# Gating stage: v normalised and half the token mix done inside the last u blocks, waits moved to their uses, feed-forward counts opened first

## The edit

In the gating stage:

- `token_mix(band)` becomes a function. Bands 0 to 3 are issued in the last u block ahead of its rows k = 3 to 6, bands 4 to 7 in the output product ahead of f = 2. The output product waits for four bands gated (`y_ready`) and then for each low part at its own f.
- ScalarE squares v between the high parts of the second u block. VectorE takes the moments, normalises v in four passes between the low parts, and gates bands 0 to 3 before it takes the last u block out of PSUM. ScalarE makes the high parts of the first y bands between those of the output weights.
- The wait for the bias b_v gets a semaphore of its own; that for the two layer-norm rows moves to the normalisation. The order of loads stays. At the opening four turned parts of x come ahead of the first weights, and the first low part of block 1 comes before the root of the mean square.

In the feed-forward stages the two opening counts (`relu_done`, `h_low`) are raised first on their engines.

```diff
--- before.py
+++ after.py
@@ -1488,7 +1488,8 @@
         def out_raw(f):
             return raw[f // 4 % 2][:, (f % 4) * D:(f % 4 + 1) * D]
 
-        rows_in, b_s_in, ws_in, masked = (sem(n) for n in ("g_rows_in", "b_s_in", "ws_in", "ws_masked"))
+        b_v_in, rows_in, b_s_in, ws_in, masked = (sem(n) for n in (
+            "g_b_v_in", "g_rows_in", "b_s_in", "ws_in", "ws_masked"))
         w_high, w_used = sem("g_w_high"), sem("g_w_used")
         w_low = [sem(f"g_w_low_{by}") for by in ("dve", "pool")]
         v_biased, v_gelu, v_centred, v_square, v_ready = (sem(n) for n in (
@@ -1511,7 +1512,7 @@
                         sp.dma_start(raw[j % 2].rearrange("p (k n) -> p k n", k=KC),
                                      w_in[:, :, col_of[j]:col_of[j] + BANK]).then_inc(w_raw[j], 16)
                     if j == 1:
-                        sp.dma_start(b_v[:, :], rows_to_all(c.row("b_v"))).then_inc(rows_in, 16)
+                        sp.dma_start(b_v[:, :], rows_to_all(c.row("b_v"))).then_inc(b_v_in, 16)
                         sp.dma_start(ln_g[:, :], rows_to_all(c.row("ln_g"))).then_inc(rows_in, 16)
                         sp.dma_start(ln_b[:, :], rows_to_all(c.row("ln_b"))).then_inc(rows_in, 16)
                         sp.dma_start(w_sT[:, :, :].rearrange("p g i -> p (g i)"), d["w_sT"]).then_inc(ws_in, 16)
@@ -1525,6 +1526,17 @@
 
             @block.tensor
             def _(pe):
+                def token_mix(band):
+                    pe.wait_ge(masked, 1)
+                    pe.wait_ge(v_ready, TC)
+                    pe.wait_ge(u_scaled, FB * (3 if band < 4 else 4))
+                    for g in (2 * band, 2 * band + 1):
+                        for tc in range(TC):
+                            at = (g % 2) * T + tc * P
+                            ins = nc.tensor.matmul(c.banks[:, band, at:at + P], v_t[:, tc, g * P:(g + 1) * P],
+                                                   w_sT[:, g, :], start=True, stop=True)
+                    ins.then_inc(s_done, 1)
+
                 turn.pe_turn(pe)
                 for j in range(NB):
                     if j == 2:
@@ -1553,6 +1565,8 @@
                     else:
                         pe.wait_ge(u_scaled, FB * (j - NB - 1))
                     for k in range(KC):
+                        if j == 2 * NB - 1 and k >= 3 and k < 7:
+                            token_mix(k - 3)
                         pe.wait_ge(w_low[k % 2], (KC * j + k) // 2 + 1)
                         for f in range(FB):
                             for n, (a, b) in enumerate(THREE):
@@ -1560,21 +1574,13 @@
                                     c.banks[:, (j % 2) * FB + f, 0:T], w_part[a][:, k, f * P:(f + 1) * P],
                                     x_part[b][:, k, :], start=k == 0 and n == 0, stop=k == KC - 1 and n == 2)
                         ins.then_inc(w_used, 1)
-                pe.wait_ge(masked, 1)
-                pe.wait_ge(v_ready, TC)
-                for g in range(GROUPS):
-                    if g % 2 == 0:
-                        pe.wait_ge(u_scaled, FK // 2 + g // 2 + 1)
-                    for tc in range(TC):
-                        at = (g % 2) * T + tc * P
-                        ins = nc.tensor.matmul(c.banks[:, g // 2, at:at + P], v_t[:, tc, g * P:(g + 1) * P],
-                                               w_sT[:, g, :], start=True, stop=True)
-                    if g % 2:
-                        ins.then_inc(s_done, 1)
-                pe.wait_ge(y_low, TC * 2)
                 for f in range(FK):
+                    if f == 2:
+                        for band in range(4, 8):
+                            token_mix(band)
                     pe.wait_ge(w_low[f % 2], (OUT0 + f) // 2 + 1)
-                    pe.wait_ge(y_low, max(f // 2 + 1, TC * 2))
+                    pe.wait_ge(y_ready, 2 * TC)
+                    pe.wait_ge(y_low, f // 2 + 1)
                     for tc in range(TC):
                         for n, (a, b) in enumerate(THREE):
                             for h in range(2):
@@ -1606,11 +1612,14 @@
                         nc.scalar.activation(uT[:, at, :], uT[:, at, :], ACT.Gelu,
                                              bias=c.col("b_u", at)).then_inc(u_ready, 1)
 
-                for k in range(KC):
+                for k in range(4):
                     turn.act_high(act, x_part[0], k)
-                    if k % 2:
-                        high_k(0, k - 1)
-                        high_k(0, k)
+                high_k(0, 0)
+                high_k(0, 1)
+                for k in range(4, KC):
+                    turn.act_high(act, x_part[0], k)
+                for k in range(2, KC):
+                    high_k(0, k)
                 for j in range(NB):
                     high(j + 1)
                     if j == 2:
@@ -1620,29 +1629,38 @@
                         act.wait_ge(v_biased, j * TC + tc + 1)
                         s = v_t[:, tc, j * BANK:(j + 1) * BANK]
                         nc.scalar.activation(s, s, ACT.Gelu, accum_out=sums[:, tc, j:j + 1]).then_inc(v_gelu, 1)
-                high(NB + 1)
+                high_k(NB + 1, 0)
                 for tc in range(TC):
                     act.wait_ge(v_centred, 1)
                     act.wait_ge(v_square, tc)
                     nc.scalar.activation(centred, v_t[:, tc, :], ACT.Square, bias=mom[:, 0, tc:tc + 1],
                                          accum_out=mom[:, 1, tc:tc + 1]).then_inc(v_square, 1)
+                    for k in ((1, 2, 3), (4, 5, 6, 7))[tc]:
+                        high_k(NB + 1, k)
                 gelu_u(NB)
-                for j in range(NB + 1, 2 * NB):
-                    if j + 1 < 2 * NB:
-                        high(j + 1)
-                    gelu_u(j)
+                high(NB + 2)
+                gelu_u(NB + 1)
+                high(NB + 3)
+                gelu_u(NB + 2)
+
                 def high_out(f):
                     act.wait_ge(out_in[f // 4], 16)
-
                     act.wait_ge(w_used, OUT0 + f - 3 if f >= 4 else OUT0 - KC + 2 * f + 2)
                     nc.scalar.activation(out_place(0, f), out_raw(f), ACT.Copy).then_inc(w_high, 1)
 
-                for f in range(4):
-                    high_out(f)
-                for b in range(GROUPS // 2):
+                def high_y(b):
                     act.wait_ge(y_ready, b + 1)
                     nc.scalar.activation(y_part[0][:, 2 * b:2 * b + 2, :], uT[:, 2 * b:2 * b + 2, :],
                                          ACT.Copy).then_inc(y_high, 1)
+
+                for i in range(4):
+                    if i < 3:
+                        high_out(i)
+                    high_y(i)
+                high_out(3)
+                gelu_u(2 * NB - 1)
+                for b in range(4, GROUPS // 2):
+                    high_y(b)
                 for f in range(4, FK):
                     high_out(f)
 
@@ -1684,18 +1702,23 @@
                         v.tensor_tensor(uT[:, FB * (j - NB) + f, :], c.banks[:, (j % 2) * FB + f, 0:T], spread[:, :],
                                         ALU.mult).then_inc(u_scaled, 1)
 
-                for k in range(KC):
+                for k in range(4):
                     turn.dve_low(dve, x_part[1], x_part[0], k)
-                    if k % 2:
-                        low(0, k - 1, k)
-                c.dve_rstd(dve, turn.dve_squares(dve, xn), rstd)
+                low(0, 0, 2)
+                for k in range(4, KC):
+                    turn.dve_low(dve, x_part[1], x_part[0], k)
+                low(0, 2)
+                mean_square = turn.dve_squares(dve, xn)
+                low(1, 0, 2)
+                c.dve_rstd(dve, mean_square, rstd)
                 for tc in range(TC):
                     v.tensor_scalar(c.diag[:, tc, :], c.ident[:, :], rstd[:, tc:tc + 1], None, ALU.mult).then_inc(
                         diagonal, 1)
-                dve.wait_ge(rows_in, 48)
                 for j in range(NB):
-                    low(j + 1)
+                    low(j + 1, 2 if j == 0 else 0)
                     dve.wait_ge(w_used, KC * (j + 1))
+                    if j == 0:
+                        dve.wait_ge(b_v_in, 16)
                     for tc in range(TC):
                         v.scalar_tensor_tensor(v_t[:, tc, j * BANK:(j + 1) * BANK], c.banks[:, j * TC + tc, :],
                                                rstd[:, tc:tc + 1], b_v[:, j * BANK:(j + 1) * BANK], ALU.mult,
@@ -1704,48 +1727,70 @@
                 dve.wait_ge(v_gelu, NB * TC)
                 chain(dve, v.tensor_reduce(mom[:, 0, :], sums[:, :, :], AX.X, ALU.add))
                 v.tensor_scalar(mom[:, 0, :], mom[:, 0, :], -1.0 / SGU, None, ALU.mult).then_inc(v_centred, 1)
-                low(NB + 1, 2)
-                dve.wait_ge(spread_ready, 1)
-                scale_u(NB)
-                low(NB + 2, 0, 2)
+                low(NB + 1, 2, 4)
                 dve.wait_ge(v_square, TC)
                 var = mom[:, 1, :]
```

(87 more changed lines are left out.)

## The program it belongs to

```python
def _spatial_gating_mixer(h, w_in, b_in, ln_g, ln_b, w_s, b_s, w_out):
    bsz, seq, _ = h.shape
    z = jax.nn.gelu(h @ w_in + b_in, approximate=False)
    u, v = jnp.split(z, 2, axis=-1)
    v = _layernorm(v, ln_g, ln_b, LN_EPS)
    v = v.reshape(bsz, seq // SGU_BLOCK, SGU_BLOCK, SGU_GROUPS, SGU_GROUP_DIM)
    w_s = w_s * _sgu_mask()[None].astype(w_s.dtype)
    s = jnp.einsum('gij,bnjgc->bnigc', w_s, v) + b_s.T[None, None, :, :, None]
    y = u * s.reshape(bsz, seq, SGU_WIDTH)
    return y @ w_out

def _squared_relu_mlp(h, w1, w2):
    return jnp.square(jax.nn.relu(h @ w1)) @ w2
```

## The kernel as it stood

| what | value |
|---|---|
| median time | 2052.31 us |
| time of the profiled execution | 2056.73 us |
| its span | 2055.0 us |
| TensorE busy | 1804.6 us (88%) |
| VectorE busy | 770.2 us (37%) |
| ScalarE busy | 520.7 us (25%) |
| GpSimd busy | 212.3 us (10%) |
| mean granted TensorE clock | 0.953 |

### One profiled run, no edit

The page is one execution under the profiler, slowest core; times in us unless marked ns, Lnnn a source line. Parts: engine busy times, 40 slices in busy tenths (PEclk is TensorE's granted clock), DMA queues, the critical chain, the costliest instruction groups (busy, mean ns, idle before and its releaser), DMA issues. The chain is left out here.

```text
span 2055.0 us, 28922 instructions
## 1 busy us (share of the span) xinstructions
PE 1804.6 (88%) x11506; PEld 1113.2 (54%) x11506; DVE 770.2 (37%) x1364; ACT 520.7 (25%) x804; POOL 212.3 (10%) x149
## 2 busy tenths in 40 slices
PE   6887599998989898989988889798998998888997
PEld 5664233333333333333333368777997776847996
DVE  7923411111111111111111263836555647436555
ACT  4511111110111011101110235425442303215442
POOL 3511400000000000000000034320000103300000
PEclk9999799999999999999999989998999999988998
DMA  7312799999999999999999655329441431118530
GB/s 260 135 42 79 333 409 428 428 428 426 429 428 428 428 427 427 428 428 428 427 426 428 290 199 189 144 84 326 163 163 38 173 103 51 75 28 300 187 140 31
DMA packets 104399, 554.11 MB, mean 270 GB/s; under 512 B 17377, under 2 KB 27618, under 8 KB 78898
## 3 DMA queue, kind: packets, MB, share of 16 engines
q1 hardware_dynamic: 104338, 553.26, 66.6%
HBM read 551.15 MB, written 2.10 MB: 269 GB/s over the span
## 5 line engine op out<-in xcount | busy, mean ns | idle before, releaser
L1214 PE MATMUL banks<-ring,xsT 128*64 128x512 f32 x2048 | 458.0, 597 | 41.9 <-DMA ring<-in_w_up 41.0
L1214 PEld LDWEIGHTS banks<-ring,xsT 128*64 128x64 f32 x2048 | 143.2, 137 | 350.7 <-issue 266.5
L1313 DVE TENSOR_SCALAR glu<-banks 128x512 f32<-128x512 f32 x32 | 22.1, 692 | 663.2 <-PE banks L1221 663.2
L1250 PE MATMUL banks<-ring,hT 128*64 128x512 f32 x1024 | 230.2, 603 | 22.0 <-ACT hT L1269 22.0
L1858 PE MATMUL banks<-f_xT_hi,f_w_hi 128*128 128x256 f32 x512 | 146.7, 287 | 21.2 <-issue 21.2
L1250 PEld LDWEIGHTS banks<-ring,hT 128*64 128x64 f32 x1024 | 71.5, 138 | 158.6 <-issue 130.5
L1858 PE MATMUL banks<-f_xT_hi,f_w_lo 128*128 128x256 f32 x512 | 146.6, 286 | 0.0
L1858 PE MATMUL banks<-f_xT_lo,f_w_hi 128*128 128x256 f32 x512 | 146.6, 286 | 0.0
L1265 ACT ACTIVATE sig<-glu 128x512 f32<-128x512 f32 x32 | 20.1, 629 | 478.2 <-DVE glu L1313 478.2
L267 PE MATMUL banks<-w_arena 128*128 128x256 f32 (+1 forms) x400 | 120.1, 462 | 5.9 <-ACT w_arena L2649 3.6
L1858 PEld LDWEIGHTS banks<-f_xT_hi,f_w_hi 128*128 128x128 f32 x512 | 100.1, 195 | 24.4 <-issue 22.6
(11 more groups left out here) (411 smaller groups left out, 2766.5 us busy)
## 6 DMA issues: line engine op xcount, KB each, us to landing
ring<-in_w_up SPq DMA_DIRECT2D x128, 2048.0 KB, 24.8
ring<-in_w_down SPq DMA_DIRECT2D x64, 2048.0 KB, 20.4
ring<-in_ffn_w SPq DMA_DIRECT2D x30, 2048.0 KB, 9.0
m_raw<-in_w_in SPq DMA_DIRECT2D x7, 2048.0 KB, 8.2
ring<-in_sgu_in SPq DMA_DIRECT2D x7, 2048.0 KB, 8.8
w_arena<-in_w_rkv SPq DMA_DIRECT2D x6, 2048.0 KB, 12.9
ring<-in_sgu_out SPq DMA_DIRECT2D x4, 2048.0 KB, 7.5
m_raw<-in_w_out SPq DMA_DIRECT2D x2, 2048.0 KB, 7.8
```

The source lines that it names most:

```text
L1214: ins = nc.tensor.matmul(c.banks[CAP * h:CAP * (h + 1), bank, :], xsT[:, k, :], up_slot[k // 2][:, o:o + BANK], start=k == 0, stop=False)
L1250: ins = nc.tensor.matmul(c.banks[CAP * h:CAP * (h + 1), DOWN, :], hT[:, at:at + CAP], down_slot[half][:, o:o + BANK], start=k == 0, stop=k ...
L1313: v.tensor_scalar(glu[:, :], c.banks[:, GLU, :], LIMIT, None, ALU.min).then_inc(glu_ready, 1)
```

## On the chip

The edit hardly moved the run time (-0.3%).

| kernel | median, us | runs | ratio to before, 95% interval |
|---|---|---|---|
| before | 2052.74 | 12 (2049.75 to 2056.13) | |
| after | 2047.34 | 12 (2043.01 to 2050.82) | 0.997 (0.9959 to 0.998) |

The change makes the kernel 5.4 us faster by the medians; the interval of the ratio spans 4 to 8 us. The profiled execution took 2043.59 us (span 2041.9, mean granted clock 0.958), which is 13.1 us less than the profiled one of before. That is more than the change is worth, so the stages are told apart. The first rows are of the timeline of the kernel after (start, duration, engine, line): the first turned part of x that ScalarE makes in the gating stage and in the two feed-forward stages, VectorE's sum into x at the end of the first feed-forward stage, and its first instruction of the final norm.

The account below looks back on a forecast made before the run. The prediction took TensorE to bound the kernel where the change acts, with its idle time to be gained. Its terms, 9.3 + 2 - 2.5 + 0 + 1, about 10 us, gave 2042.5 us, range 2036 to 2049.

Parts of the forecast that it names:

- The wait ahead of the output product: Gating stage, after the token mix: TensorE's 9.3 us wait goes, plus about 2 us of low clock behind it.
- What is taken back: Gating stage: two new hold-ups, at the third u block and in the output product, cost about 2.5 us together.
- the first low part of the third u block: Gating stage: two normalisation passes in a row ahead of this low part should hold it up by about 1 us.
- the weights of step f = 4 of the output product: Split only after the last four bands are gated, which should hold up the output product by about 1.5 us.
- The opening of the gating stage: The moved wait brings nothing: row k = 1 needs GpSimd, which sits behind the load of w_sT; 0 us.
- The feed-forward stages: the step that failed: First `up` some 8 us earlier; the 9.3 us wait moves to the first `down`, clock falls; about 1 us gained together.
- The sum: Whole kernel: 9.3 + 2 - 2.5 + 0 + 1, about 10 us gained, so 2042.5 us.

## Afterwards

### Why the prediction was right in the whole and wrong in one step

The main cause of the measured 5.4 us is that VectorE's gating of the first four bands now runs under the last u block. With the gating part alone the kernel took 2044.83 us, where the kernel before took 2053.31 beside it. With those four bands mixed behind the u block instead, it took 2050.71 us against 2051.8, ratio 0.9993 (0.9981 to 1.0005), and a wait of 6.8 us for VectorE returned. Against the gain stand some 2 to 3 us by the times, 3.4 us by the stages, that raising the two opening counts of the feed-forward stages early costs.

The wait ahead of the output product (y times the output weights). The prediction counted its 9.3 us and 2 us of low clock behind it. This was right: the wait is gone, and TensorE works at a clock of 1.00 through the end of the u blocks, where a window of 4 us after the old wait had 0.52. The output product no longer follows an idle stretch of TensorE.

What is taken back. Two stalls were priced at 1 us (the first low part of the third u block) and 1.5 us (the weights of step f = 4 of the output product); the trace has 0.9 and 1.4. One of 1.9 us was overlooked: the first band of the token mix inside the last u block waits until VectorE has taken the third u block out of PSUM. That stands in program order behind four low parts, and the four took 6.89 us, where four of them take 2.5 us at the stage's opening, while GpSimd waits for a load. VectorE's timeline of the kernel before at the opening, then of the kernel after:

```profile
1229.66 2.50 DVE L1678 TENSOR_TENSOR g_w_lo<-ring,g_w_hi 128x512 fp32r<-128x512 f32 x4 [4.25 <-DMA ln_b_sb<-in_rows]
...
1298.14 6.89 DVE L1696 TENSOR_TENSOR g_w_lo<-ring,g_w_hi 128x512 fp32r<-128x512 f32 x4
1304.96 1.40 DVE L1702 TENSOR_TENSOR uT<-banks,g_spread 128x256 f32<-128x256 f32 x4
```

and GpSimd's of the kernel after, in the same time:

```profile
1297.83 6.65 POOL L1672 TENSOR_TENSOR g_w_lo<-ring,g_w_hi 128x512 fp32r<-128x512 f32 x4 [6.67 <-ACT g_w_hi L1601]
```

Both engines do the same kind of subtraction out of SBUF side by side, 1.7 us apiece and one of each every 1.71 us, where VectorE's takes 0.69 us alone and GpSimd's 1.3. The Trainium skill, "SBUF — State Buffer", section "SBUF: two separate sides", says that the two engines share a pair of ports which one instruction holds to its end. By that rule the engines would take turns: 0.69 + 1.3 is 2.0 us for a pair of subtractions, against the 1.7 measured. The trace has both slowed and starting by turns, but at less than that sum. That these two collide here was not tested by itself.

In all, the gating stage was to gain 8.8 us (9.3 + 2 - 2.5). It gained 9.5 us against one trace of before and 7.5 against another of the same code. That the sum came out so near is partly luck: the 1.9 us that were overlooked are made up by things it left out. Two old waits for low parts in the u blocks, 1.2 us together, are gone (the 0.9 us there now are the stall priced above), and against the first of the two traces the v blocks end 0.85 us earlier.

The opening of the gating stage. It was to bring nothing, since GpSimd stands behind the load of w_sT. The mechanism is right: the load lands 22.7 us after the stage's first part of x, and 22.9 before (all eight traces have 22.1 to 23.1), and TensorE's wait is now one of 8.3 us for GpSimd where it was 4.0 for VectorE and 1.6 for GpSimd. The last v block ends 0.85 us earlier than in the one trace of before (60.75 against 61.60 us after that point), but 0.9 later than in the other (59.83). So no gain is seen beyond the scatter.

The feed-forward stages: the step that failed. Here `up` is the product with the first weights and `down` the one with the second. The prediction said that TensorE's wait of 9.3 us ahead of the first `up` would move ahead of the first `down`, that the clock would fall again, and that about 1 us would still be gained, without a price for that clock. The first two are what happened, but the third has the wrong sign. TensorE did two `up` early and then waited 8.6 us in the first stage and 6.4 us in the second, for the first h_lo (the low part of the first `up`'s squared output), which VectorE makes behind four splits of the second weights. Its waits at `down` in the kernel after, for 1180 to 1460 and for 1820 to 1860 us (total, times, longest):

```profile
PE banks L1913 <- DVE f_h_lo L2016: 8.6, 1, 8.6
...
PE banks L1913 <- DVE f_h_lo L2016: 6.4, 1, 6.4
```

How early the first `down` could then start is seen by counting from each stage's first part of x. In the second stage it started at 20.7 us (1850.58 - 1829.84); before, the second `up` ended at about 21.8 (its relu at 1865.86 - 1843.93 = 21.9), so 1 us was won. In the first stage next to nothing was won: 21.5 us (1392.66, the end of the first h_lo, less 1371.16) against 21.6 (1407.87 - 1386.27). There the second weights also came later. ScalarE's row of their splits in the kernel after:

```profile
1386.01 3.90 ACT L1945 ACTIVATE f_w_hi<-ring 128x1024 fp32r<-128x1024 f32 x4 [4.07 <-DMA ring<-in_ffn_w]
```

It starts 14.85 us behind the stage's first part of x, where it was 13.56 before (1399.83 - 1386.27). In this stage all eight traces fall into two groups, by when the counts are raised: last 13.56, 13.57 and 13.86 us, first 14.85 to 16.18 us. In the second stage the three with the counts last have 13.97 to 14.07 us, and of the five with the counts first two have 14.02 and 14.04, among them the kernel after, and three 15.26 to 15.47, so the 1 us won there is not won every time. Why these loads land 1 us or more later wasn't tested.

Behind the wait comes the larger loss. Before, the `up` matmuls had raised the clock ahead of the first `down`, in a stretch where the path ran through loads anyway. The granted clock, by windows of the kernel after, through the wait, 3 us behind it, and the next 5.2:

```profile
1384.10:1392.70 8.60, 0.00 (x0) 0.00 (x0) 5.43 (x7) 5.84 (x8) 0.00 (x0) 0.68 1.04 397
1392.70:1395.70 3.00, 2.98 (x7) 2.40 (x8) 2.85 (x4) 1.43 (x3) 0.00 (x0) 0.50 1.02 398
1395.70:1400.90 5.20, 5.20 (x32) 4.67 (x32) 0.15 (x1) 0.06 (x1) 0.00 (x0) 0.83 1.05 393
```

and of the kernel before, from the first `down` on:

```profile
1407.80:1413.80 6.00, 6.00 (x40) 5.47 (x40) 3.12 (x4) 1.90 (x5) 0.00 (x0) 1.00 1.03 391
```

ScalarE's relu of the third `up`, behind this `down`, in the kernel after and in the kernel before:

```profile
1400.84 0.38 ACT L1965 ACTIVATE f_relu<-banks 128x256 f32<-128x256 f32 x1 [6.68 <-PE banks L1903]
...
1413.69 0.38 ACT L1920 ACTIVATE f_relu<-banks 128x256 f32<-128x256 f32 x1 [3.83 <-PE banks L1858]
```

It came 29.68 us after the stage's first part of x and not 27.42: 2.26 us, which is the whole loss of the stage. In the second stage it came at 28.64 us (1858.48 - 1829.84) and not 27.55 (1871.48 - 1843.93), 1.1 us, again the stage's loss: 1 us won ahead of the `down` and 2 lost behind it. Filling the first stage's wait with full-size matmuls of no use kept the clock at 1.00 and brought that relu to 27.90 us, where the same kernel without them had 30.27 us, with the first `down` starting at 22.0 and 21.9 us. The counts alone on the kernel before gave 2055.13 us, ratio 1.001 (0.9998 to 1.0021). The Trainium skill, "TensorE: Matmul & The Clock Gate", section "What's actually happening", says that the clock is cut by default and that activity releases it; the trace agrees, with 1.00 while the second `up` runs and 0.50 behind 8.6 us of nothing.

The sum. By stages it was 9.3 + 2 - 2.5 + 0 + 1, about 10 us. Measured by stages it is 9.5 - 3.4 = 6.2 us, by the medians 5.4. The term for the feed-forward stages was +1 and measured -3.4, off by 4.4 us, and that is nearly the whole distance of 4.8 us between 2042.5 and 2047.34 us. The time lies within the stated range of 2036 to 2049 us.

What stays open. The cost of the early counts is 3.4 us in one trace and 5.6 in another; by times it is 2.5 us (the gating part alone against the whole change) and 1.8 us, with an interval that touches zero (the counts alone). The clock is shown as the cause in the first stage's trace, and the reason for its later loads was not found. The kernel that holds the clock, 2046.73 us, was not faster by its times than the same one without the added matmuls, 2046.60.

One reason may be the RWKV stage between the two feed-forward stages. Its code is the same in every kernel, and still its time goes against that of the stage ahead of it: the four traces with 196.70 us or more in the first feed-forward stage have 261.90 to 262.53 us in RWKV, the four with 195.34 us or less have 263.22 to 265.07. Summed over the three stages the whole change took 657.96 us, the gating part alone 656.35 and the kernel before 655.84, so by these traces the early counts cost 1.6 to 2.1 us in the whole change and not 3.4; alone on the kernel before, with 660.79 us, they cost 5.0 and not 5.6. Whether RWKV gives part of the loss back or this is chance was not tested.

### What to carry to other kernels

Put work that one engine must wait for inside the last block of work that doesn't need it, and compare program orders on the engine that does it: here putting four bands of a token mix, 3.7 us of TensorE, into the last block hid the 6.8 us that TensorE waited for VectorE with the same bands behind it. Before letting TensorE start early, ask what its second wait will be: if the start only moves an idle stretch to behind its first work, the clock that this work had raised is lost where it counts, and starting late, right ahead of the work on the path, can be better: by 1.1 to 3.9 us a stage in these traces. Judge a change of 5 us in a program of 2000 by stages, counted from the same instruction in each trace, and by twelve runs, never by one.

### What the runs showed of the hardware

A busy TensorE was not enough for its clock here. Twenty-eight matmuls with one partition of weights, bf16 zeros, put between the second `up` and the first `down` of a feed-forward stage, back to back over 8.95 us, show the engine 100% busy, and the granted clock fell from 1.00 to 0.50 under them; with 48 matmuls of 128x128 weights and 256 columns in the same place it stayed at 1.00. Which of the differences matters (the one partition, the type, the zeros) was not tested.

Untouched code moves by microseconds between executions: eight traces have the start of the gating stage at 1203.87 to 1209.45 us, with the same code ahead of it.
